# Building the next norm's transposed input in PSUM at two stage borders, before x itself is updated

### Which function is being tuned?

```python
f = _swiglu(_rmsnorm(x, ffn1_pre_g), ffn1_w_gate, ffn1_w_up, ffn1_w_down)
x = x + 0.5 * _rmsnorm(f, ffn1_post_g)     # the border: new x ...
h = _rmsnorm(x, mix_pre_g)                 # ... normed again ...
qkv = h @ w_qkv                            # ... into the projections of the mixing stage
...
f = _swiglu(_rmsnorm(x, ffn2_pre_g), ffn2_w_gate, ffn2_w_up, ffn2_w_down)
x = x + 0.5 * _rmsnorm(f, ffn2_post_g)     # the second border
h = rms_norm(x, ab_norm)
proj = h @ ab_w_in
```

### What was edited?

At the two borders above (p = 0 and 2 in the code), TensorE no longer transposes the new x for hT chunks 0 to 3. `old_x` multiplies the old x by the identity into the PSUM chunks, and `new_x` adds `postw` times a diagonal matrix of the row factors, made by VectorE in `row_diagonal`. The filler matmuls there are gone. VectorE's updates of x move back and change order to k = 1, 3, 0, 2: k = 1 and 3 still come ahead of the transposes of the second column half, k = 0 comes after the low parts of hT chunks 0 to 3, and k = 2 after all low parts. `wait_x` gives the new order to every engine that waits for a half of x.

```diff
--- before.py
+++ after.py
@@ -301,7 +301,7 @@
             "gu_high", "gu_split", "dn_high", "dn_split",
             "gate_ready", "up_ready", "silu_ready", "prod_done", "act_high", "act_ready", "down_done",
             "ffn_bank", "mix_t0",
-            "psq_done", "pstd_ready", "gained", "x_ready", "final_gain", "final_pool", "final_dve", "final_act",
+            "psq_done", "pstd_ready", "gained", "diag_ready", "old_x", "x_ready", "final_gain", "final_pool", "final_dve", "final_act",
             "proj_done", "proj_free", "raw_ready", "qkvar_ready", "qkstd_ready", "xn_ready", "t2_ready",
             "rop_ready", "ropT_psum", "ropT_evac",
             "s_ready", "max_ready", "p_ready", "pn_ready", "pt_psum", "pt_ready", "v_done", "o_high", "o_ready",
@@ -353,7 +353,7 @@
         def wait_x(engine, p, k):
 
 
-            order = (0, 1, 2, 3) if p in (1, 6) else (0, 2, 1, 3)
+            order = (0, 1, 2, 3) if p in (1, 6) else (1, 3, 0, 2) if p in (0, 2) else (0, 2, 1, 3)
             engine.wait_ge(s["x_ready"], 4 * p + order.index(k) + 1)
 
         def unit_bank(pos):
@@ -491,6 +491,24 @@
                     i = nc.tensor.transpose(chunk(n, c)[:, t * P:(t + 1) * P], x[:, t, c * P:(c + 1) * P],
                                             ident[:, :])
                     if t == 1:
+                        i.then_inc(s["hT_psum"], 1)
+
+            def old_x(n):
+
+                for t in range(TT):
+                    for c in range(4):
+                        i = nc.tensor.matmul(chunk(n, c)[:, t * P:(t + 1) * P], x[:, t, c * P:(c + 1) * P], ident[:, :],
+                                             start=t == 0, stop=False)
+                i.then_inc(s["old_x"], 1)
+
+            def new_x(n, t):
+
+                pe.wait_ge(s["gained"], 4 * (n - 1) + t + 1)
+                pe.wait_ge(s["diag_ready"], n - 1 + t + 1)
+                for c in range(4):
+                    i = nc.tensor.matmul(chunk(n, c)[:, t * P:(t + 1) * P], postw[:, t, c * P:(c + 1) * P],
+                                         prod_s[:, 0, t * P:(t + 1) * P], start=False, stop=t == TT - 1)
+                    if t == TT - 1:
                         i.then_inc(s["hT_psum"], 1)
 
             def fill(n, b):
@@ -769,10 +787,9 @@
             fill(7, 1)
 
             ffn(0, 0, lambda: rest_of_x(0))
-            fill(5, 7)
-            transposes(1, 0, 0)
-            fill(3, 7)
-            transposes(1, 1, 0)
+            old_x(1)
+            for t in range(TT):
+                new_x(1, t)
             project_first(0, 1, False, lambda: rest_of_x(1))
             for v in range(1, 3):
                 project(0, v, False)
@@ -839,10 +856,9 @@
             ffn(1, 2, lambda: transposes(2, 1, 1))
 
 
-            fill(5, 7)
-            transposes(3, 0, 0)
-            fill(3, 7)
-            transposes(3, 1, 0)
+            old_x(3)
+            for t in range(TT):
+                new_x(3, t)
             def stick_scores(b):
 
 
@@ -1856,6 +1872,11 @@
                                                        ALU.mult, ALU.add)
                 i.then_inc(s["x_ready"], 1)
 
+            def row_diagonal(p, t):
+
+                nc.vector.tensor_scalar(prod_s[:, 0, t * P:(t + 1) * P], ident[:, :], st["prinv"][:, t:t + 1], None,
+                                        ALU.mult).then_inc(s["diag_ready"], 1)
+
             def after_ffn(p):
 
 
@@ -1864,16 +1885,20 @@
                     wait_bank(dve, p, k)
                     gained(p, k)
                 row_factor(p, 0)
-                normed_x(p, 0)
+                row_diagonal(p, 0)
                 gained(p, 1)
                 row_factor(p, 1)
-                normed_x(p, 2)
+                row_diagonal(p, 1)
                 normed_x(p, 1)
                 norm_low(p + 1, range(2))
                 gained(p, 3)
                 norm_low(p + 1, range(2, 3))
                 normed_x(p, 3)
-                norm_low(p + 1, range(3, KC))
+                norm_low(p + 1, range(3, 4))
+                dve.wait_ge(s["old_x"], p // 2 + 1)
+                normed_x(p, 0)
+                norm_low(p + 1, range(4, KC))
+                normed_x(p, 2)
                 norm_rows(p + 1)
 
             def head_max(m):
```

### What does the profiler show before the change?

How to read it: one execution, slowest core, us unless ns; L and a number is a source line. 1 busy time by engine, 2 the same in 40 slices (tenths; PEclk the granted TensorE clock), 3 DMA queues, 4 the chain that set the end, 5 groups by cost and what they waited for, 6 DMA issues and landing times.

```text
span 1092.8 us, 18963 instructions
## 1 busy us (share of the span) xinstructions
PE 1076.6 (99%) x7134; PEld 945.1 (86%) x7134; DVE 790.7 (72%) x1082; ACT 589.1 (54%) x845; POOL 214.7 (20%) x222
## 2 busy tenths in 40 slices
PE   9999999999999999999999999999999999999996
PEld 8888889898788888898998888888899888888886
DVE  5867776886678888766776788777559557776674
ACT  6546444667666445455785544454443565544453
POOL 0006000031069997000000497000000000000000
PEclk9999999999999999999999999999999999999999
DMA  7765455342345646453344655644434235545541
GB/s 257 288 246 203 173 175 205 112 163 78 119 163 193 231 173 230 173 198 111 133 138 154 228 199 189 223 180 174 172 124 163 100 120 197 207 173 193 205 140 40
DMA packets 36514, 189.65 MB, mean 174 GB/s; under 512 B 3824, under 2 KB 4592, under 8 KB 21616
## 3 DMA queue, kind: packets, MB, share of 16 engines
q1 hardware_dynamic: 34160, 181.48, 46.1%
q10 hardware_dynamic: 2016, 6.43, 1.7%
q0 software_dynamic: 288, 1.05, 0.3%
HBM read 187.90 MB, written 1.05 MB: 173 GB/s over the span
## 4 chain that ended last, share of the span: by engine, by line
PE 88%; DVE 5%; ACT 4%; issue 1%; DMA 1%; SPq 0%; ACTq 0%; DVEq 0%
PE ps L532 23%; PE ps L585 20%; PE ps L535 12%; PE ps L618 10%; PE ps L720 6%; PE ps L539 6%; PE ps L559 1%; PE ps L640 1%; DVE gu_low L1664 1%; PE ps L491 1%; PE ps L673 1%; PE ps L704 1%; PE ps L686 1%; DMA gu_raw<-in_wgu 1%; ACT gu_high L1081 1%
## 5 line engine op out<-in xcount | busy, mean ns | idle before, releaser
L532 PE MATMUL ps<-hT,gu_high 128*128 128x512 f32 x1152 | 409.8, 398 | 0.0
L535 PE MATMUL ps<-hT,gu_low 128*128 128x256 f32 x1152 | 323.3, 281 | 0.0
L532 PEld LDWEIGHTS ps<-hT,gu_high 128*128 128x128 f32 x1152 | 216.5, 188 | 53.6 <-DVE gu_low L1788 0.4
L535 PEld LDWEIGHTS ps<-hT,gu_low 128*128 128x128 f32 x1152 | 217.5, 189 | 2.7
L1788 DVE TENSOR_TENSOR gu_low<-gu_raw,gu_high 128x2048 fp32r<-128x2048 f32 x83 | 196.5, 2368 | 7.2 <-ACT gu_high L1185 4.1
L1185 ACT ACTIVATE gu_high<-gu_raw 128x2048 fp32r<-128x2048 f32 x84 | 160.3, 1909 | 9.3 <-PE ps L539 8.2
L1161 ACT ACTIVATE ffn_s<-ffn_s 128x256 f32<-128x256 f32 x88 | 36.8, 418 | 178.9 <-DVE ffn_s L1755 142.4
L1792 DVE TENSOR_TENSOR dn_low<-dn_raw,dn_high 128x1024 fp32r<-128x1024 f32 x84 | 112.4, 1338 | 2.7 <-ACT dn_high L1193 2.7
L1770 DVE TENSOR_TENSOR ffn_s<-ps,ffn_s 128x256 f32<-128x256 f32 x72 | 30.6, 425 | 111.9 <-ACT ffn_s L1173 111.9
L1664 DVE TENSOR_TENSOR gu_low<-gu_raw,gu_high 128x2048 fp32r<-128x2048 f32 x36 | 83.4, 2316 | 34.6 <-ACT gu_high L1081 34.6
L1193 ACT ACTIVATE dn_high<-dn_raw 128x1024 fp32r<-128x1024 f32 x84 | 88.7, 1056 | 36.3 <-PE ps L585 36.3
(11 more groups left out here) (317 smaller groups left out, 1851.4 us busy)
## 6 DMA issues: line engine op xcount, KB each, us to landing
gu_raw<-in_wgu SPq DMA_DIRECT2D x126, 1024.0 KB, 4.8
dn_raw<-in_wdn SPq DMA_DIRECT2D x88, 512.0 KB, 5.2
x<-in_x SPq DMA_DIRECT2D x2, 512.0 KB, 5.7
gu_raw<-in_wgu SPq DMA_DIRECT2D x2, 512.0 KB, 6.3
scratch<-in_glu ACTq DMA_DIRECT2D x1, 1024.0 KB, 7.3
scratch<-in_biasM ACTq DMA_DIRECT2D x1, 1024.0 KB, 4.9
out_x<-scratch SPq DMA_DIRECT2D x4, 256.0 KB, 2.6
s5in<-in_s5in ACTq DMA_DIRECT2D x1, 768.0 KB, 4.3
```

The costliest lines, as they stand in the source:

```text
L532: nc.tensor.matmul(out, gu[0][:, sl, o:o + P], hT_both[:, k, :, :].rearrange("p a s -> p (a s)"), start=k == 0, stop=False)
L535: i = nc.tensor.matmul(out[:, 0:SEQ], gu[1][:, sl, o:o + P], hT[0][:, k, :], start=False, stop=k == KC - 1)
```

### What were the times without the change?

| what | before |
|---|---|
| median of 3 runs (lowest to highest) | 1094.03 us (1093.9 to 1094.33) |
| the profiled execution: its own time, span in the trace | 1094.62 us, 1092.8 us |
| TensorE busy, mean granted clock | 99% of the span, 0.998 |
| VectorE, ScalarE, GpSimd busy | 72%, 54%, 20% |
| first border: last down matmul issued, first projection begins, its chunk 4 begins | 196.66, 201.58, 205.84 |
| second border: the same three | 497.69, 502.61, 506.86 |
| first border: second row tile's Square starts, its reciprocal on VectorE starts | 206.23, 207.76 |
| second border: the same two | 507.26, 508.79 |

### Did it help?

About level: a run takes 0.38% more time than it did.

The changed kernel takes 1098.97 us (median of 6 runs, 1097.72 to 1099.62) against 1094.29 us for the kernel before (6 runs): a ratio of 1.0038, 95% interval 1.0028 to 1.0048, so it is slower by 4.2 us (3.1 to 5.3 us by that interval); the two medians lie 4.7 us apart. The forecast was 1098.8 us, with a range of 1096.7 to 1100.4 us.

The account below looks back on a forecast made before the run. At both borders TensorE waits for a VectorE and ScalarE chain, shortened in front but lengthened in its middle. Losses of 2.8 us in the first mixing stage and 2.0 at the second border take 1094.03 to 1098.8 us, range 1096.7 to 1100.4.

Parts of the forecast that it names:

- The front: Start of the border's VectorE/ScalarE chain: TensorE's plain float32 sums finish the first chunk some 0.4 us earlier than before.
- The middle: ScalarE's first Square waits for late half k = 0, starting near 204.6, not 201.89; TensorE's chunk 4 loses 1.3 us.
- The back: Second Square waits for half k = 2; reciprocal 2.8 us late, costing the first mixing stage 2.8, the second border 2.0.
- the slack ahead of the broadcast: At the second border TensorE reaches its broadcast 0.87 us after the row factor is ready, so it loses only 2.0.
- The forecast's way to be faster: VectorE reaches k = 0 early, norm hides behind first projection, leaving twice the front's 0.4: 1093.2 us; faster by over 0.2%: 0.04.

### Why was the prediction right?

**Main cause.** The kernel is slower because VectorE writes two halves of x later, and ScalarE's two Squares for the next norm, fixed in its program order, wait for them. With those two updates alone moved forward again, TensorE's new sums kept and the fillers still gone, the kernel took 1093.55 us against 1094.16 us before (ratio 0.9993, 0.9983 to 1.0002), where the change as made had 1.0038. In the trace of the changed kernel the first Square waits 2.61 us for half k = 0 and the second 1.29 us for half k = 2.

**The front was forecast to gain some 0.4 us, and gained 0.35.** The forecast had the new float32 sums run without a gap from the end of the down sums. They do, in two instructions to a matmul at some 0.11 us each (16 in 1.78 us, from 196.68 to 198.46), and the first low parts come 0.35 us earlier relative to that end. The Trainium skill ("FP8 and Floating Point Precision", TensorE Precision Notes) has a true float32 product take four passes through the array. The trace comes near that price, 2 x 0.111 = 0.22 us for 128 columns, where three float32r passes of 256 columns take 0.36 us, which is 0.06 for one pass of 128; but it shows two instructions to a matmul, and the number of passes in them is not shown.

**The middle was right in its mechanism, a little too large.** The forecast let ScalarE's Square start near 204.6 behind a row of VectorE operations worth 4.0 us, and chunk 4 lose 1.3 us. The row took 3.65 us (200.39 to 204.04 in the chain), since neighbouring VectorE operations overlap: an update that is 0.74 us long costs 0.67 in the chain, a low part of 0.48 costs 0.39. Square to chunk 4 took 1.38, not 1.49. TensorE's chunk 4 was 0.85 us late, not 1.3, counted from the first reciprocal that VectorE takes at the border (9.14 for 8.29).

**The back was right in its mechanism, and too large by the same 0.5 us.** The forecast had the second row factor 2.8 us late, the first mixing stage losing all of it and the second stage 2.0 (its own numbers, 2.8 less a slack of 0.87, give 1.9). Counted from the border's first reciprocal, the factor came 2.26 us late (12.47 for 10.21), the third projection 2.25 and the second border's broadcast 1.43: 3.7 us in place of 4.8. The forecast that the slack ahead of the broadcast would absorb a part of it held, and the broadcast now waits 0.42 us.

**The total was closer than its parts, and that was luck.** The forecast of 4.8 us was 1.1 over the 3.7 us that the two borders lose in the trace; the term that was too large is the row of VectorE operations, 4.0 us where 3.65 were measured. The traced execution, the quickest, has a span 3.1 us over the span before, and the medians are 4.7 us apart. The forecast had no term for what lies between: TensorE's granted clock is not the same in every execution. The quickest execution of the changed kernel had a mean granted clock of 0.998 and lies 3.4 us over the median before; the other five had 0.996 or 0.997 and lie 4.1 to 5.3 us over it (0.001 of 1096 us is 1.1 us).

The variants fall into two such groups, and the two borders account for the lower one. With the update of k = 0 alone moved forward, four executions took 1095.34 to 1095.75 us, 1.2 to 1.6 over the 1094.16 before, where the borders lose 1.44; the other six took 1097.08 to 1098.50. With ScalarE's order changed, two took 1095.23 and 1095.44, 1.1 and 1.3 over, where the borders lose 1.28; the other eight took 1096.68 to 1097.23. With k = 2 alone moved forward, eight took 1095.44 to 1096.11, 1.3 to 2.0 over, where the borders lose 1.70, and two some 1097.6. With both updates moved forward all eleven are in the lower group, and of 33 executions of the kernel before three are in the upper. The upper groups had mean granted clocks of 0.996 or 0.997, the lower ones of 0.997 to 0.999. The two traces of these variants that were taken in an upper group (1097.21 us with ScalarE's order changed, 1097.66 with k = 2 alone) each have a stretch of some 3 us near 0.50; the traces from the lower groups have none up to 1030 us.

What lowers the clock in the changed kernel stays open. The variants with a large upper group have a TensorE wait of 1.77 us ahead of the third projection, as the changed kernel has, and the trace of one of them (ScalarE's order changed, 1097.21 us) has the clock at 0.50 behind that wait. The traces of the changed kernel and of k = 0 alone have it at 1.00 behind the same wait, but both are of the lower group. With filler matmuls put into the wait the changed kernel still took 1099.42 us (1097.84 to 1100.94), and its traced execution had the fall of the clock in the first block instead. With both updates early the extra is gone.

**The forecast's way to be faster** was that VectorE might reach half k = 0 soon enough for the norm to hide again. It did not in the change as made, but putting that update and k = 2 forward is exactly what brought the time back. TensorE's sums are then worth 0.27 and 0.26 us at the two borders by the trace, and the time does not show them beyond its interval.

### What carries over to other kernels?

When an update is postponed off one chain, list every reader of what it writes, on all engines, and look at what stands behind each reader in its engine's program order: here a Square without urgency of its own held up chunk 4 of the normed input and the row factor. Put the postponed work into idle time of its engine that lies ahead of the first reader (VectorE idled 0.49 us ahead of its first low part and 1.91 us ahead of the low part of chunk 4). And size a row of operations on one engine by the spacing of their starts in the chain, not by their lengths: 3.65 us against 4.0 here.

### What did the runs show of the hardware?

Behind a wait of 1.77 us on TensorE, the granted clock fell to 0.50 (1.2 GHz) in the traced execution with ScalarE's order changed and came back near 219, about 3 us after work resumed at 215.80; behind waits of 1.77 and 1.76 us in two other traces (the change as made, and k = 0 alone early) it stayed at 1.00. In two traces it fell to 0.50 in the first block, at 12 to 14, behind TensorE waits of 1.99 us (k = 2 alone early) and 2.71 us (filler matmuls put into the wait ahead of the third projection). The same wait need not have the same effect in every execution, and one trace is not enough to price it: executions of one kernel, the one before included, lie in two groups some 2 us apart, the upper one with a mean granted clock of 0.996 or 0.997.
